# Two moves inside the DeltaNet heads: the keys' factors on VectorE, and the values' silu on ScalarE

**Trace summary.** How to read it: one execution, slowest core, us unless ns; L and a number is a source line. 1 busy time by engine, 2 the same in 40 slices (tenths; PEclk the granted TensorE clock), 3 DMA queues, 4 the chain that set the end, 5 groups by cost and what they waited for, 6 DMA issues and landing times. The chain is left out here.

```text
span 1448.5 us, 19320 instructions; the slowest of 8 cores (1438.8 to 1448.5 us)
## 1 busy us (share of the span) xinstructions
PE 1273.2 (88%) x7255; PEld 1094.0 (76%) x7255; DVE 841.4 (58%) x1724; ACT 596.9 (41%) x1325; POOL 252.2 (17%) x156
## 2 busy tenths in 40 slices
PE   3999999999999999995879879898889898986866
PEld 1778888888888888884656768787778787875755
DVE  5532255225532354226567796878787878788623
ACT  3344433433343433443234534545454545454322
POOL 1311112111211121112232412010101010100103
PEclk9999999999999999998889989999999999998779
DMA  7512111122112210203230331212121212121002
GB/s 207 90 30 59 53 51 30 45 59 60 39 35 60 60 45 29 60 20 112 74 94 3 91 75 36 55 48 55 48 55 48 55 48 55 48 55 41 11 30 88
DMA packets 75139, 81.77 MB, mean 56 GB/s; under 512 B 30848, under 2 KB 59656, under 8 KB 74792
## 3 DMA queue, kind: packets, MB, share of 16 engines
q1 hardware_dynamic: 75048, 80.55, 21.2%
HBM read 70.31 MB, written 10.22 MB: 56 GB/s over the span
## 5 line engine op out<-in xcount | busy, mean ns | idle before, releaser
L571 PE MATMUL bank<-h_hi,w_hi 128*128 128x512 f32 x672 | 274.9, 409 | 5.5 <-POOL w_lo L2128 5.5
L571 PE MATMUL bank<-h_hi,w_lo 128*128 128x512 f32 x672 | 264.3, 393 | 0.0
L571 PE MATMUL bank<-h_lo,w_hi 128*128 128x512 f32 x672 | 263.2, 392 | 0.0
L2128 POOL TENSOR_TENSOR w_lo<-w_raw,w_hi 128x1024 fp32r<-128x1024 f32 (+1 forms) x64 | 149.8, 2342 | 612.5 <-ACT w_hi L1762 612.5
L1205 DVE SCALAR_TENSOR_TENSOR arena<-bank,arena 128x384 f32<-128x384 f32 (+2 forms) x96 | 51.7, 538 | 249.1 <-PE bank L642 248.9
L571 PEld LDWEIGHTS bank<-h_hi,w_hi 128*128 128x128 f32 x672 | 127.4, 190 | 29.1 <-issue 6.2
L571 PEld LDWEIGHTS bank<-h_hi,w_lo 128*128 128x128 f32 x672 | 126.8, 189 | 28.0
L571 PEld LDWEIGHTS bank<-h_lo,w_hi 128*128 128x128 f32 x672 | 127.5, 190 | 22.6
L1762 ACT ACTIVATE w_hi<-w_raw 128x1024 fp32r<-128x1024 f32 (+1 forms) x88 | 89.6, 1021 | 68.7 <-PE bank L571 43.1
L1799 ACT ACTIVATE arena<-bank 128x512 f32<-128x512 f32 (+1 forms) x96 | 50.3, 524 | 147.8 <-PE bank L654 147.4
L599 PE MATMUL bank<-h_hi,w_hi 128*128 128x512 f32 x240 | 104.3, 435 | 4.6 <-POOL w_lo L2128 2.5
(11 more groups left out here) (242 smaller groups left out, 2447.0 us busy)
## 6 DMA issues: line engine op xcount, KB each, us to landing
w_raw<-d_wA SPq DMA_DIRECT2D x40, 512.0 KB, 3.9
w_raw<-d_wB SPq DMA_DIRECT2D x40, 512.0 KB, 3.8
arena<-d_xT SPq DMA_DIRECT2D x16, 512.0 KB, 8.4
arena<-gate_rows SPq DMA_DIRECT2D x24, 256.0 KB, 4.8
arena<-xch SPq DMA_DIRECT2D x8, 528.0 KB, 4.3
xch<-arena SPq DMA_DIRECT2D x4, 528.0 KB, 6.2
xch<-arena SPq DMA_DIRECT2D x8, 264.0 KB, 4.7
arena<-bias_copies SPq DMA_DIRECT2D x16, 128.0 KB, 6.8
```

The source lines that it names most:

```text
L571: mm = pe.matmul(ps_proj[n][:, :], wt, ht, start=(r == 0), stop=(r == per - 1))
L2128: pool.tensor_tensor(w_lo[:, b, 0:n], w_raw[:, b, 0:n], w_hi[:, b, 0:n].bitcast(F32), ALU.subtract).then_inc(w_lo_done, 1)
```

**Starting point.**

| | before |
|---|---|
| time, median of 3 | 1518.54 us (1451.6 to 1597.31) |
| profiled execution, its own time | 1450.84 us |
| its span (slowest core) | 1448.5 us |
| PE busy | 1273.2 us (88%) |
| DVE busy | 841.4 us (58%) |
| ACT busy | 596.9 us (41%) |
| POOL busy | 252.2 us (17%) |

**Task.**

```python
qkv = silu(centred_conv(proj[..., :3 * DN_WIDTH], conv_w))
q = l2_normalize(q) * DN_HEAD_DIM ** -0.5
k = l2_normalize(k)                       # k * rsqrt(sum(k * k) + EPS)
A = where(strict, einsum(kb, kc) * decay, 0)
sol = triangular_solve(A, rhs)            # unit lower triangular, per chunk
def step(state, xs):                      # one step per chunk, forward and backward
    v_new = u_i - w_i @ state
    out = qd_i @ state + qk_i @ v_new
    state = state * exp(gl_i) + kd_i.T @ v_new
...
return (o_norm(o_fwd + o_bwd) * silu(z)) @ w_out
```

**Patch.** In the head's first part VectorE makes the keys' factors of head h + 1 (`token_factors`) after the first group's last sums and the third group's second sums, no longer ahead of all last sums. In step 3 ScalarE does the silu of the values of head h + 1 after it has evicted a projection and rounded the weights of the queries of head h + 2 (`take_projection`, with its `split`), no longer ahead of them. VectorE's `split` of those same weights moves from the first to the second background place of step 4; the one in step 7 stays where it was.

```diff
-SPLIT_STEPS = ((4, 2), (7, 3))
+SPLIT_STEPS = (((4, 1), 2), ((7, 0), 3))
...
                 for g in range(2):
                     add_rows(g, second_made, 6, second_out)
-                if more:
-                    token_factors(h + 1)
                 for g in range(UNIT_GROUPS):
                     dve.wait_ge(fin_made, G0 + (g + 1))
...
                     mv.then_inc(fin_out, 1)
                     if g == 0:
                         add_rows(2, second_made, 6, second_out)
+                        if more:
+                            token_factors(h + 1)
...
                     if more > 1:
                         for step, which in SPLIT_STEPS:
-                            if (step, 0) == (i, part):
+                            if step == (i, part):
                                 split(B0 + 4 * (h + 2) + which, which % 2)
...
-                    if more and i == SILU_V_AT:
-                        silu(h + 1, 2)
                     if more > 1:
                         for which, n, step in FILL_STEPS:
                             if step == i and which < 2:
                                 take_projection(h + 2, which, n)
+                    if more and i == SILU_V_AT:
+                        silu(h + 1, 2)
```

**Estimate beforehand.** The prediction took a head to be bound by a chain over three engines, almost wholly on VectorE in steps 4 to 7. Gains of 3.0 and 1.4 us, 4.4 us off 1450.84 us, gave 1446.4 us, range 1439 to 1457 us.

**Outcome.** Change in run time: -0.2%.

| | before | after |
|---|---|---|
| time, median | 1453.1 us (14 runs) | 1449.02 us (14 runs) |
| profiled execution, its own time | 1450.84 us | 1447.99 us |
| its span (slowest core) | 1448.5 us | 1445.8 us |
| PE / DVE / ACT busy | 1273.2 / 841.4 / 596.9 us | 1269.3 / 840.4 / 596.7 us |

The ratio of after to before is 0.998, with a 95% interval of 0.9971 to 0.999. The ratio leaves out the runs in which a whole die was slowed; the first median of before, 1518.54 us, was such a run, and the medians in the table count them in.

What follows compares the result with a forecast made beforehand.

Steps and rivals of the forecast that it cites:

- The factors' term: Keys' factors put behind the first group's last sums overlap a wait: about 0.2 us in seven heads, 1.4 us won.
- The wait in step 4: VectorE's 2.70 us wait for ScalarE's rounded weights goes; some 2.2 us for TensorE's product replaces it, about 0.5 us won.
- 0.5 us in six heads, 3.0 us: Step 4's gain from moving the silu and the remainder: 0.5 us a head, 3.0 us over six heads.
- The prediction's way to the slower side: Remainder between state's update and next right side delays each following step 1.23 us: 7.4 us in six heads, 1458 us.
- no change by 2%: Whole kernel's time stays within 2% of before, chance 0.96; faster or slower by over 2%, 0.02 each.

**Why the prediction was right in direction and too large.**

**The main cause of the gain.** The time fell by 0.2% (0.1 to 0.29%, 2.9 us). By the stages of the profiled executions most of it is the keys' factors, the small vectors that VectorE makes for the next head: it now makes them behind the first group's last sums and the third group's second sums, and not ahead of them. From the start of TensorE's sums of squares to VectorE's first product of the next head's triangular chunks (`make_low`) every core takes 5.62 us in place of 5.96 in every one of six heads, and 5.94 in place of 6.43 us in the mean of the seventh, 2.5 us in all. In the six heads TensorE had its full clock there; in the seventh the cores below it took 6.90 us before and after, so this part too wins only at full clock, and some of the seventh head's 0.49 us is the clock of the two executions. With this part alone the stretch was 5.62 us in six heads as well. That it is most of the kernel's gain is not shown by a time: that kernel took 0.9993 of before, and its interval (0.9957 to 1.0029) is too wide to price it.

**The factors' term was too small.** The prediction put it at 0.2 us in seven heads, 1.4 us, without a sum for the 0.2; it measured 0.34 us a head and 2.5 us in all. The mechanism held at full clock: TensorE's 0.43 us gap ahead of its last group went, and so did VectorE's wait for that group. After the change VectorE runs without a wait from the third group's second sums through the factors and the last sums, and this run sets the end of the stretch.

**The wait in step 4: right at full clock.** The prediction said that VectorE's 2.70 us wait for the rounded weights would go, that about 2.2 us for TensorE's product for the state's update would take its place, since ScalarE's row of work in step 3 stays as long, and that 0.5 us would be won. At full TensorE clock the trace has a 2.20 us wait, and from the right side of step 4 to that of step 5 it takes 7.59 us in place of 8.10 us ("steps 4 to 5" below).

**The step that failed is "0.5 us in six heads, 3.0 us".** It came to 0.15 us in the mean, 0.9 us in six heads. The prediction took one head as it stands, at full clock, and multiplied. It did not count that the new order moves the end of this wait from ScalarE to TensorE, and with that makes the stretch depend on TensorE's clock. Before, it took 8.09 to 8.21 us at whatever clock. Now it takes 7.59 us at full clock, and up to 8.81 us where the granted clock is lower, for then TensorE's product comes later (2.11 us in place of 1.26 behind its own pause, and VectorE waits 3.31 us in place of 2.20) and the weights' remainder of 1.22 us still stands between the state's update and the next right side. In 23 of 48 pairs of core and head the clock was lower, and these took 8.38 us, 0.21 us more than such heads took before.

The prediction's way to the slower side was this remainder, at 1.23 us a head with nothing won; what it brought at the lower clock is a loss of 0.21 us. How many heads have the lower clock differs from one execution to the next, 13 to 24 of 48 in the profiled executions of the four kernels with a changed step 4 and all the work, so the mean of 0.15 us is that of this execution. With the same two moves in step 4 and without the factors' it was 0.12 us, and with the remainder's alone 0.25 us.

The kernels before and after with a third of TensorE's filled-in products left out, in which the clock was below full in this stretch in over 90% of the pairs, show it from the other end: there the whole change made steps 4 to 5 longer, from 8.31 to 8.50 us. Their times, 1430.62 and 1430.71 us in 4 runs each, are too spread to show a gain of 1 to 3 us or its absence.

**The silu's move does nothing at full clock in this change.** With the remainder's move alone, the silu where it was, steps 4 to 5 took the same 7.59 us at full clock. With the silu's move alone, and the remainder ahead of the substitution as before, they took 6.60 us at full clock, the best of all; but at a lower clock 8.08 us in the mean, the next step gave 0.37 us back, and the kernel took 0.9995 of before (0.9963 to 1.0026). In a head at the lower clock VectorE waited there 1.94 us for TensorE's product for the state's update, so TensorE bounds what can be won in step 4.

**The sum.** 1.4 + 3.0 = 4.4 us were forecast, 1446.4 us. The two terms measured 2.5 and 0.9 us, and some 1.3 us went in other stretches of the two profiled executions; the measured gain is 2.9 us. The median of 1449.02 us lies within 1439 to 1457 us, and no change by 2% was right. The seven heads of the two profiled executions differ by 2.1 us, which is the two terms less the 1.3; the 2.9 us are from all the runs, with 1.5 to 4.2 us as their interval.

**What stays open.** In the profiled executions the second to sixth heads had a mean granted clock of 0.973 before and 0.959 after, and full clock throughout in 17 and 7 of 40. The kernels with a part of the change had 0.959 to 0.969, and 8 to 15 of 40. Whether a shorter head is granted less clock as a rule, or this is how these executions fell, no run settles: with a third of the filled-in products left out the clock was lower still (0.950), which speaks against "too much work" as the reason and no further. Nor is it shown why 1.3 us of the two parts did not arrive: from the transposes of the inverses to the sums of squares a head took 14.93 us before and 15.19 us after, and 14.79 and 14.95 us where this stretch had its full clock, so the clock is not the whole of it.

**What to carry to other kernels.**

Before a wait is taken away, look at what ends next, and on which engine: a gain that is limited by TensorE is worth its full size only at the clock at which the row was taken, so read the granted clock of that stretch in every repetition and on every core, not in one. Small work with a late consumer goes behind the work that TensorE waits for; that gain was the same 0.34 us in every head at full clock, and nothing on the cores whose clock was lower there. A move of work that merely changes which wait VectorE has (2.70 us for ScalarE to 2.20 us for TensorE) brings the difference of the two, not the wait.

**What the runs showed of the hardware that was not expected.**

Leaving out a third of the filled-in products lowered the granted clock: the second to sixth heads went from 0.973 to 0.950 in the kernel before, and the clock was below full in steps 4 to 5 in 44 of 48 pairs of core and head, where it was 16 of 48 with all products. The kernel was still 1.6% faster (0.9842). What the page "TensorE: Matmul & The Clock Gate" of the Trainium skill says (section "What's actually happening"), "the default state is throttled, and activity releases the throttle", is in line with that. Yet in the changed kernel TensorE's pause in step 4 was the same 1.99 us in a head that kept the full clock (a granted clock of 1.00 over the 5.00 us of this stretch) and in one that did not (0.79 over 6.11 us), so the pause alone does not decide it.
